# Rebuilding the first RMS norm of a streaming encoder step: sums of squares in natural layout, row factors broadcast by a matmul, and four small loads on another queue

### What does this kernel compute?

```
def rmsnorm(x, g):
    xf = x.astype(jnp.float32)
    r = lax.rsqrt(jnp.mean(xf * xf, axis=-1, keepdims=True) + EPS)
    return (xf * r * g.astype(jnp.float32)).astype(x.dtype)
...
    xn = rmsnorm(x, norm_mix_g)
    proj = xn @ w_in.astype(x.dtype)
    ...
    bbr = cr[..., None] * br - ci[..., None] * bi
    bbi = cr[..., None] * bi + ci[..., None] * br
```

### Which lines change?

Six edits, all in the first stage.

1. The sums of squares are taken from x in natural layout (tokens on partitions): ACT squares each 96x2048 tile as it lands, with a running sum per token (three activations). The mean, the root and the correction step run on 96x3 elements.
2. To bring the factor of each token onto all partitions, DVE scales an identity by it (three 96x96 tiles, `diag`), and PE multiplies ones by that (three matmuls); DVE copies the result out of PSUM. The four squarings, seven additions and the matmul of the old sum are gone.
3. PE transposes the vector rows (`cv`) before x, not behind the norm; so it first waits for all twelve loads of `rows_in`.
4. ACT copies its even groups `m` with the square root between the first and the second, issues `cache_conv` after them, rounds weight block 0, and only then issues the four router loads.
5. `b_re`, `b_im`, `c_re`, `c_im` move to SP's queue, behind weight block 2 and ahead of weight block 3.
6. In block 0 alone PE takes both groups that read `x_low` late (`low_last`).

The core of the diff:

```
@@ SP @@
-            for b in (2, 3):
-                load(U_PLAN[b], slots.use(U_PLAN[b]), cols(w_in, b * 256, 256), 256)
+            load(U_PLAN[2], slots.use(U_PLAN[2]), cols(w_in, 2 * 256, 256), 256)
+            for h, name in enumerate(("b_re", "b_im")):
+                sp.dma_start(at(BR + 512 * h, PAIRS, HC), i_[name][0].rearrange("(r g) p h -> (g p) r h", g=2))\
+                    .then_inc(sem("bc_in"), 16)
+            for h, name in enumerate(("c_re", "c_im")):
+                sp.dma_start(at(CR + 512 * h, KC, PS), i_[name][0].rearrange("(t g) h p -> (g h) t p", g=8))\
+                    .then_inc(sem("bc_in"), 16)
+
+            load(U_PLAN[3], slots.use(U_PLAN[3]), cols(w_in, 3 * 256, 256), 256)
@@ PE, split_products @@
-                    if low_ready:
-                        pe.wait_ge(*low_ready[half])
-                    for c, out in enumerate(outs):
-                        for k in ks:
-                            last = mm(out, wh[:, k - half * kh, c * P:(c + 1) * P], xl[:, k, :], False, False)
-                    last.then_inc(sem("w_high_used"), 1)
+                    for low_half in (range(half, half + 1) if not low_last else range(2) if half else ()):
+                        if low_ready:
+                            pe.wait_ge(*low_ready[low_half])
+                        wh = weights_high[:, low_half * 2048:(low_half + 1) * 2048].rearrange("p (k c) -> p k c", c=width)
+                        for c, out in enumerate(outs):
+                            for k in range(low_half * kh, (low_half + 1) * kh):
+                                last = mm(out, wh[:, k - low_half * kh, c * P:(c + 1) * P], xl[:, k, :], False, False)
+                        last.then_inc(sem("w_high_used"), 1)
@@ PE @@
-            column_sums(xn, 5, sem("sum1"), sem("ms1"))
...
+            pe.wait_ge(sem("diag"), 1)
+            for j in range(NT):
+                last = mm(pb[:, 5, j * TOK:(j + 1) * TOK], ones[0:TOK, :], at(DIAG, NT, TOK, rows=TOK)[:, j, :], True, True)
+            last.then_inc(sem("r_bc"), 1)
@@ ACT @@
+            for j in range(NT):
+                act.wait_ge(sem(f"x_in{j}"), 16 if j < 2 else 32)
+                if j > 0:
+                    act.wait_ge(sem("ssx"), j)
+                act.activation(at(SQX, D, rows=TOK), nat[:, j, :], ACT.Square,
+                               accum_out=at(SSX + j, 1, rows=TOK)).then_inc(sem("ssx"), 1)
@@ DVE @@
+            v.tensor_scalar(var_, ss, 1.0 / D, EPS, ALU.mult, ALU.add).then_inc(sem("v1"), 1)
...
+            for j in range(NT):
+                ins = v.tensor_scalar(diag[:, j, :], at(IDENT, TOK, rows=TOK), sd_x[:, j:j + 1], None, ALU.mult)
...
+            chain(v.tensor_copy(r, pb[:, 5, 0:N]))
+            dve.wait_ge(sem("xt_act"), 4)
+            dve.wait_ge(sem("xt_dve"), 4)
             dve.wait_ge(sem("cv_out"), 1)
```

More of the change, by code:

```diff
@@ L458, in products, with split_products @@
                 return last
-            def split_products(weights_high, s, block, kt, width, high, low, outs, high_ready=(), low_ready=()):
+            def split_products(weights_high, s, block, kt, width, high, low, outs, high_ready=(), low_ready=(), low_last=False):
                 kh = kt // 2
@@ L492, in _ @@
             pe.wait_ge(sem("consts"), 5)
-            pe.wait_ge(sem("x_in"), 64)
+            pe.wait_ge(sem("rows_in"), 16 * 12)
+            pe.wait_ge(sem("dt_rows"), 1)
+            o = 0
+            for n, r in enumerate((P, TOK, 124, 124)):
+                last = pe.transpose(pb[:, 4, o:o + r], at(ROWS + n * P, P, rows=r), ident[0:r, 0:r])
+                o += r
+            last.then_inc(sem("cv_t"), 1)
+            for j in range(NT):
+                pe.wait_ge(sem(f"x_in{j}"), 16 if j < 2 else 32)
             nat = at(XNAT, NT * D, rows=TOK).rearrange("p (j k c) -> p j k c", j=NT, c=P)
@@ L511, in column_sums @@
                 last.then_inc(out, 1)
-            column_sums(xn, 5, sem("sum1"), sem("ms1"))
[L516 to L523, removed]
+            pe.wait_ge(sem("diag"), 1)
+            for j in range(NT):
+                last = mm(pb[:, 5, j * TOK:(j + 1) * TOK], ones[0:TOK, :], at(DIAG, NT, TOK, rows=TOK)[:, j, :], True, True)
+            last.then_inc(sem("r_bc"), 1)
+            pe.wait_ge(sem("cache_in"), 16)
             for c in range(KC):
@@ L537, in _ @@
                 split_products(w_high_uv, s, b, KD, 256, x_high, x_low, [pb[:, q + c, 0:N] for c in range(2)],
[L538 removed]
+                               *(x_ready if b == 0 else ()), low_last=b == 0)
             slots.loop(V_PLAN, 4)
@@ L828, in _ @@
                 act.dma_start(at(ROWS + (2 + t) * P, P, rows=124), cw[124 * t:124 * t + 124, :]).then_inc(sem("rows_in"), 16)
[L829 to L835, removed]
@@ L844, in _, with evict_xt @@
-            for m in range(0, KD // 2, 2):
+            nat = at(XNAT, NT, D, rows=TOK)
+            for j in range(NT):
[4 more added lines that the diff above has]
+                               accum_out=at(SSX + j, 1, rows=TOK)).then_inc(sem("ssx"), 1)
+            def evict_xt(m):
                 act.wait_ge(sem("xt_t"), m + 1)
@@ L846, in _ @@
                 act.activation(xt[:, 2 * m:2 * m + 2, :], pb[:, 0:2, 0:N], ACT.Copy).then_inc(sem("xt_act"), 1)
-            def squares(src, dst, n_ready, out):
-                for g in range(4):
-                    n_ready(g)
-                    act.activation(dst[:, 4 * g:4 * g + 4, :], src[:, 4 * g:4 * g + 4, :], ACT.Square).then_inc(out, 1)
-            def xt_ready(g):
-                act.wait_ge(sem("xt_act"), g + 1)
-                act.wait_ge(sem("xt_dve"), g + 1)
-            squares(xt, xn, xt_ready, sem("sq1"))
+            evict_xt(0)
@@ L860, in high_half @@
+            act.wait_ge(sem("v1"), 1)
+            act.activation(at(SSX + 2 * NT, NT, rows=TOK), at(SSX + NT, NT, rows=TOK), ACT.Sqrt).then_inc(sem("sd1"), 1)
+            evict_xt(2)
+            evict_xt(4)
+            evict_xt(6)
+            act.wait_ge(sem("cv_t"), 1)
+            act.activation(cv, pb[:, 4, 0:472], ACT.Copy).then_inc(sem("cv_out"), 1)
+            act.dma_start(at(CACHE, DC, rows=PAD), i_["cache_conv"][0, 0]).then_inc(sem("cache_in"), 16)
             def high_half(wh, s, fill, half, n):
@@ L1130, in root @@
                 return sd
[L1133 to L1144 removed]
+            r = at(SBT, N)
+            dve.wait_ge(sem("r_bc"), 1)
+            chain(v.tensor_copy(r, pb[:, 5, 0:N]))
+            dve.wait_ge(sem("xt_act"), 4)
+            dve.wait_ge(sem("xt_dve"), 4)
             dve.wait_ge(sem("cv_out"), 1)
```

59 lines of the change are left out of this document (31 added, 28 removed).

### What did one profiled run look like?

The page is one execution under the profiler, slowest core; times in us unless marked ns, Lnnn a source line. Parts: engine busy times, 40 slices in busy tenths (PEclk is TensorE's granted clock), DMA queues, the critical chain, the costliest instruction groups (busy, mean ns, idle before and its releaser), DMA issues.

```text
span 1754.6 us, 23960 instructions
## 1 busy us (share of the span) xinstructions
PE 1455.9 (83%) x9152; PEld 1242.4 (71%) x9153; DVE 774.5 (44%) x919; ACT 425.5 (24%) x541; POOL 517.5 (29%) x216
## 2 busy tenths in 40 slices
PE   1499989988889859989997788888888888888850
PEld 1399976655666649889995767777777777777750
DVE  0897019999999971757036311111111111111126
ACT  0434321111000134322334112222222222222223
POOL 0567753332223356567673100000000000000013
PEclk9999989988888869999999788888888888888875
DMA  8244522222221403426445047777777777777774
GB/s 188 102 144 132 188 70 96 96 96 96 96 85 58 144 1 145 174 98 213 144 143 198 0 163 276 316 316 315 307 287 295 314 316 316 314 309 287 294 234 130
DMA packets 119318, 328.82 MB, mean 187 GB/s; under 512 B 17669, under 2 KB 91965, under 8 KB 104343
## 3 DMA queue, kind: packets, MB, share of 16 engines
q1 hardware_dynamic: 102560, 318.52, 49.0%
q10 hardware_dynamic: 16055, 5.16, 1.4%
q0 software_dynamic: 672, 4.72, 1.1%
HBM read 316.28 MB, written 12.11 MB: 187 GB/s over the span
## 4 chain that ended last, share of the span: by engine, by line
PE 60%; DVE 17%; issue 13%; ACT 3%; ACTq 2%; POOL 2%; DMA 1%; DVEq 1%; POOLq 0%; SPq 0%
PE pb L447 59%; DVE arena L1326 3%; DVE arena L1273 3%; DVE arena L1272 2%; DVE arena L1287 1%; ACTq L831 1%; DVE arena L1531 1%; DVE arena L1530 1%; ACT arena L1052 1%; DMA arena<-slot_rows,arena 1%; POOL x_low L341 1%; ACT arena L1054 1%; PE pb L797 1%; DVEq L1324 1%; DVE arena L1576 0%
## 5 line engine op out<-in xcount | busy, mean ns | idle before, releaser
L447 PE MATMUL pb<-arena,weights 128*128 128x96 f32 (+1 forms) x3072 | 600.7, 370 | 30.5 <-ACT arena L1054 23.2
L447 PEld LDWEIGHTS pb<-arena,weights 128*128 128x128 f32 x3072 | 530.2, 238 | 103.2 <-issue 44.9
L447 PE MATMUL pb<-weights,arena 128*64 128x256 f32 x2048 | 232.6, 386 | 5.0 <-issue 5.0
L328 POOL TENSOR_TENSOR w_low<-weights,w_high 128x2048 fp32r<-128x2048 f32 x40 | 193.3, 4849 | 118.3 <-ACT w_high L866 118.3
L417 POOL COPY arena<-arena 128x1024 f32 x31 | 32.5, 1047 | 646.5 <-PE pb L447 646.5
L447 PE MATMUL pb<-arena 32*128 32x288 f32 (+7 forms) x480 | 121.0, 505 | 112.6 <-DVE arena L1531 49.6
L447 PEld LDWEIGHTS pb<-weights,arena 128*64 128x64 f32 x2048 | 146.4, 139 | 79.8 <-issue 9.1
L1533 DVE TENSOR_SCALAR arena<-pb 128x512 f32 x32 | 22.2, 692 | 383.5 <-PE pb L447 383.5
L447 PEld LDWEIGHTS pb<-arena 32*128 32x128 f32 (+6 forms) x480 | 68.5, 204 | 169.3 <-DVE arena L1531 64.1
L1326 DVE SCALAR_TENSOR_TENSOR arena<-arena 128x318 f32<-128x318 f32 x232 | 164.3, 781 | 0.0
L328 POOL TENSOR_TENSOR w_low<-weights,w_high_uv 128x2048 fp32r<-128x2048 f32 x24 | 111.3, 4653 | 94.7 <-ACT w_high_uv L866 94.7
(11 more groups left out here) (266 smaller groups left out, 1866.8 us busy)
## 6 DMA issues: line engine op xcount, KB each, us to landing
weights<-in_w_exp_gate SPq DMA_DIRECT2D x32, 2048.0 KB, 8.9
weights<-in_w_exp_up SPq DMA_DIRECT2D x32, 2048.0 KB, 10.5
weights<-in_w_exp_down SPq DMA_DIRECT2D x32, 2048.0 KB, 7.8
weights<-in_w_in SPq DMA_DIRECT2D x28, 2048.0 KB, 8.1
weights<-in_w_ssm_glu SPq DMA_DIRECT2D x8, 2048.0 KB, 7.6
weights<-in_w_out SPq DMA_DIRECT2D x8, 2048.0 KB, 8.1
weights<-in_w_conv_out SPq DMA_DIRECT2D x4, 2048.0 KB, 8.5
slot_rows<-weights SPq DMA_DIRECT2D x4, 1024.0 KB, 6.3
```

The lines of the kernel that those rows point to most:

```text
L328: po.tensor_tensor(w_low[:, o:o + 2048], weights[:, o:o + 2048], wh[:, half * 2048:(half + 1) * 2048], ALU.subtract)\
L447: return pe.matmul(out, lhsT, rhs, start=first, stop=last)
```

### What were the times without the change?

| | |
|---|---|
| median of 3 runs | 1758.47 us (1756.84 to 1766.43) |
| span of the profiled execution | 1754.6 us |
| PE busy | 1455.9 us, 83% of the span |
| DVE busy | 774.5 us, 44% |
| POOL busy | 517.5 us, 29% |
| ACT busy | 425.5 us, 24% |
| PE's share of the chain that ended last | 60% |

### What was predicted before the run?

Bound by the chain of waits to the first projection, ACT's 18.50 us issue of `b_im` first, then PE. Block 1 comes 28.2 us sooner; DVE's late product shrinks that to 15.2: span 1739.4, run 1743.3 us, range 1729.5 to 1749.

### Faster or slower?

Run time went down by 1.6%.

The changed kernel took 1731.56 us (median of 4 runs, 1726.22 to 1738.79), beside 1760.33 us (1756.84 to 1766.43) of the kernel before on the same chip: a ratio of 0.9839, 95% interval 0.9805 to 0.9874, or 28 us. The profiled execution took 1728.61 us, with a span of 1726.8 us. The forecast was 1743.3 us (1729.5 to 1749).

What follows compares the result with a forecast made beforehand.

Steps and rivals of the forecast that it cites:

- the forecast case: Block 7: POOL's pair catches DVE's last tables, PE waits for the product; gain 15.2 us, 1743.3 us a run; chance 0.60.
- b and c: SP's queue: the four loads, behind block 2 landing by 45, take 10 in all, to 55; DVE wants them at 75.
- The rival in which DVE is through before the pair: Block 7: DVE finishes its tables before POOL's pair, PE waits for nothing; gain 28, 1730.3 us; chance 0.22.
- Start of the multiplies: Prelude: transposes from 19.6 to 29.1, DVE's multiplies start at 31 instead of 64.53; bounds 26 and 34.
- From the multiplies to `x_low`: DVE and POOL take turns: multiplies 6.9, `w_low` 9.2, parts 7.5, small operations 0.3; `x_low` at 55 against 78.9.
- free overlap: Multiplies to `x_low`: if DVE and POOL overlapped freely, `x_low` would be done at about 46 instead of 55.
- Block 0: PE waits 6 us for `x_low` till 55, then runs slowly; block 1 at 63.5 against 91.72, 28.2 us sooner.
- The 4.3 us that I gave to `low_last`: Block 0: share of the 28.2 us from two groups that `low_last` takes out of PE's wait for `x_low`.
- the rival's sum: SP's queue: b loads at 23.5 each land at 92 or later, c adds 12; about 1770 us; chance 0.05.
- The caught tables: DVE before block 7: 29.5 us for 30.4 of work; POOL's pair at 140.4, product at 152, PE waits 10.7.
- Gain: Start of block 7: 169.45 - 152 - 2.2 = 15.2 us, after PE's wait and low clock.
- Nothing behind it changes: Behind block 7's start: the same lengths as before, so the 15.2 us gain carries to the end.

Runs made afterwards that it cites:

- the early product: Changed kernel with DVE's first V-block product moved ahead of clearing and filling `BBP` and `CPAD`, the last S5 tables: 1720.11 us, ratio 0.9784.
- a control that changed nothing in its stage: Kernel before with DVE's first V-block product moved ahead of the last S5 tables: 1750.61 us, ratio 0.9941; V blocks' end 233.2 against 233.1.
- the router loads late: Changed kernel with DVE's first V product ahead of the last tables, small rows transposed after x, router loads issued after the V blocks: 1717.34 us, ratio 0.9779.

### Why was the prediction right, and where it was off?

**Mechanism.** The waits of the forecast case all came about, though two terms ahead of them were wrong in part (the order of `w_low`, and `low_last`; both below): ACT's queue off the path, `w_low` in line with the multiplies, b and c in time, PE gaining more on DVE than DVE had to spare, DVE caught by POOL's pair for block 7, PE waiting and slow behind it. The rival in which DVE is through before the pair (0.22) did not happen. Its time of 1730.3 is nearly what was measured, but by chance: a kernel in which PE doesn't wait exists as the one with the early product, and took 1720.

**Start of the multiplies.** Said 31, from transposes at 19.6 done by 29.1; measured 30.25, 19.17 (the small rows first) and 28.45.

**From the multiplies to `x_low`.** Said 31 + 24 = 55 by turns; measured 53.09 (50.42 + 2.67), with the multiplies at 30.25. The sum held to 1.1 us, the order in it did not: I had ACT round block 0 from about 30 and so `w_low` behind the multiplies. But the rounding started at 28.25, and POOL was 0.01 us ahead of DVE and did both halves between DVE's multiplies. By free overlap it would have been 46. The Trainium skill ("SBUF — State Buffer", "Who interferes with whom") adds that an instruction of DVE with at most one input in SBUF does not contend with GpSimd outside the modes that use two ports. The traces agree: with the early product, the products with one input in PSUM took 0.69 and 0.21 during POOL's pair of 123.26, as they did in the changed kernel at 148.46 and 149.07 with POOL idle. An operation of as many columns with both inputs in SBUF took 4.97 inside POOL's pair (128.36) and 0.69 outside (134.81).

**Block 0.** Said PE would wait about 6 us and pay 2.2 for a low clock behind that, block 1 at 63.5. Block 1 came at 60.44: `x_low` was 1.9 earlier, and from there it took 7.35 instead of 8.5, as PE waited only 1.72 and the granted clock stayed at 1.00 (50 to 56). What PE waited for then was `x_high`: the multiplies were stretched by POOL, so the last of ACT's roundings, said done by 43, ended at 51.70. The 4.3 us that I gave to `low_last` were mis-sized; with the old order block 1 comes at 59.90, so the edit is worth nothing here. I had put all of `x_low` behind the `w_low` turns, though POOL's part was there at 47.6. PE did gain on DVE, by 5.5 us (from the end of `x_low` to block 1 it took 12.8 before and 7.35 now, more than the 3.3 that DVE had left), but because POOL's part was ready before PE asked for it.

**b and c.** Said 55, bounds 45 and beyond 92; issued from 30.19 to 48.81 with landings after 16.9, 12.3, 5.3 and 3.9 us, so at 52.1 at the latest. They were not alone: `b_re` was issued 0.5 us behind block 2 and 0.9 behind `xt_keep`. SP's sequencer was held as well, 7.65 us on `b_re` and 8.16 on `b_im`, which cost nothing there. DVE was never held. (In the rival's sum two loads at half of 23.5 each are 23.5 and not 12, so its case would have stood at about 1782.)

**The caught tables.** POOL's pair said at 140.4, measured at 137.22; the product said at 152, measured at 149.28; PE's wait 10.7 and 11.08; low clock 2.2 and 2.1. The twelve subtractions on the way took 56.2 us (55.94). DVE was short by more than the 0.9 of the sum: all four of its last operations, and not one or two, lay behind the pair's start. Two of the four waited for a subtraction (4.07 and 4.61 long); the sum had charged the whole pair of 9.2 in any case, so the wait came out alike. Both moments are about 3 earlier, which is block 1's 3.1.

**Gain.** Said 15.2 at the V blocks' end, measured 17.9, and that term of 2.7 is block 0's. "Nothing behind it changes" held within what can be measured. The other 9 us between the point and the measured time lie behind the V blocks, where executions of one kernel differ by as much; the sum, made against one profile, could not hold that. The profile that I summed against had the longest experts' stretch of all: 7 us over its repetition.

**What I had not seen at all.** I took 18.50 us as the price of `b_im` and read that the cure was to take the b and c loads off the queue. It was enough here only because the change moved the router loads as well, and past 28 us: with them put back the V blocks end 13.4 us later. In their new place I priced them at 2.6 us (4.2 measured, from 27.69 to 31.86), and their leaving the old one at nothing.

### What carries over to other kernels?

A load's issue can hold the engine that issues it for 7 to 18 us while megabytes are on their way, on another queue or on its own, and all work behind it in that engine's program waits. Put issues that nobody needs soon behind the arithmetic, and behind the landing of the big loads. When one engine's stage is pulled forward by tens of microseconds, compare that with the slack of each engine that feeds it: the 2.9 us that DVE had to spare turned into a wait of 11, because a late operation doesn't lose its own lateness alone but the whole turn that it falls into. Time the kernel before against itself: that gave 0.997 here, and a control that changed nothing in its stage gave 0.994.

### What did the runs show of the hardware that I had not expected?

The Trainium skill ("DMA: Bandwidth & Descriptors", "Issuing engines are not separate DMA queues") calls the time on the sequencer to start a transfer usually small beside the transfer. Here that depends on what else is on its way: `w_router_expert` (256 KB) held ACT's sequencer for 11.31 of its 20.8 us to landing when issued at 8.97, for 8.53 of 18.8 at 24.39, and for 1.09 of 11.6 at 28.13, when `w_in`'s first two blocks had landed and the next large transfer was not yet issued. The load behind it was smaller (1.5 KB) and held it for 7.15, 7.34 and 1.24. With the router loads late, at 205.94, the two took 1.14 and 1.18. In the kernel with b and c back on ACT the small one was issued at 46.40, 0.1 us behind `xt_keep`, and took 5.98. Why a load is held at one moment and one of the same size (`b_re` at 8.09, 0.41) isn't, no run here tells.

TensorE's first sixteen matmuls after an idle time of 13 us took nearly twice the time although the granted clock reads 1.00. Windows of the changed kernel (length, busy of PE, PEld, DVE, ACT, POOL, granted clock, share and rate of the DMA engines):

```profile
43.00:49.00 6.00, 5.35 (x25) 5.38 (x26) 6.00 (x5) 0.69 (x2) 4.61 (x2) 1.00 1.13 143
149.00:155.00 6.00, 5.58 (x27) 5.59 (x28) 0.28 (x2) 0.65 (x1) 0.00 (x0) 0.59 0.00 0
```

At 43.65, after 12.95 us idle, they took 4.18; at 149.42, after 11.08 idle, 4.20; in the steady run they take 2.28. In the one the record says 2.4 GHz, in the other mostly 1.2. Whether the record is late or something else slowed the first is open. It cost nothing there: the two groups ended 1.72 us before the next part of `x_high` was ready.
